# Order and pacing of the first loads, and the banks of the halo rows, in an eight-core encoder layer

## The diff under test

The second halo tile is loaded right behind the first, ahead of the gain row and the identity. The first fold load waits on the queue until the second halo tile has landed; the loads behind it wait until the third has. The third halo tile is turned into banks 0 and 1 instead of 4 and 5, and TensorE no longer waits for the low part of the first before it. On VectorE the low part of the first weights is made behind the low parts of all three halo tiles instead of behind the first; ScalarE's order is written out but stays as it was.

```diff
+EXT_BANK = (4, 6, 0)
...
         ext_load(0)
+        ext_load(1)
         sp.dma_start(g_row[:, :], t["g_mix"]).then_inc(g_ld, 16)
         sp.dma_start(ident[:, :], t["ident"]).then_inc(ident_ld, 16)
-        for e in range(1, ET):
-            ext_load(e)
+        ext_load(2)
         w_load(0)
+        sp.wait_ge(ext_ld[1], 16)
         fold_load(0)
+        sp.wait_ge(ext_ld[2], 16)
         trig_load(0)
         w_load(1)
         fold_load(1)
...
         def ext_hi(e):
             act.wait_ge(etr, e + 1)
-            nc.scalar.activation(xT_hi[...], turned(ZB + 2 * (e % 2))[:, :, 0:EROWS[e]],
+            nc.scalar.activation(xT_hi[...], turned(EXT_BANK[e])[:, :, 0:EROWS[e]],
                                  ACT.Copy).then_inc(ehi, 1)
...
         ext_hi(0)                       # ScalarE
         w_split(0)
-        for e in range(1, ET):
-            ext_hi(e)
+        ext_hi(1)
+        ext_hi(2)
         fold_square(0)
         w_split(1)
...
-            split_lo(xT_lo[:, :, cols], turned(ZB + 2 * (e % 2))[:, :, 0:EROWS[e]], xT_hi[:, :, cols])
+            split_lo(xT_lo[:, :, cols], turned(EXT_BANK[e])[:, :, 0:EROWS[e]], xT_hi[:, :, cols])
...
-        ext_lo(0)                       # VectorE
+        for e in range(ET):
+            ext_lo(e)
         w_split(0)
-        for e in range(1, ET):
-            ext_lo(e)
...
         def ext_turn(e):                # TensorE
             pe.wait_ge(enorm, e + 1)
-            if e >= 2:
-                pe.wait_ge(elo, e - 1)
-            turn_blocks(x_ext[:, e, :], ZB + 2 * (e % 2), EROWS[e]).then_inc(etr, 1)
+            turn_blocks(x_ext[:, e, :], EXT_BANK[e], EROWS[e]).then_inc(etr, 1)
```

More of the change, by code:

```diff
@@ L489, in ext_hi @@
             act.wait_ge(etr, e + 1)
-            nc.scalar.activation(xT_hi[:, :, e * P:e * P + EROWS[e]], turned(ZB + 2 * (e % 2))[:, :, 0:EROWS[e]],
+            nc.scalar.activation(xT_hi[:, :, e * P:e * P + EROWS[e]], turned(EXT_BANK[e])[:, :, 0:EROWS[e]],
                                  ACT.Copy).then_inc(ehi, 1)
@@ L655, in ext_lo @@
             cols = slice(e * P, e * P + EROWS[e])
-            split_lo(xT_lo[:, :, cols], turned(ZB + 2 * (e % 2))[:, :, 0:EROWS[e]], xT_hi[:, :, cols]).then_inc(elo, 1)
+            split_lo(xT_lo[:, :, cols], turned(EXT_BANK[e])[:, :, 0:EROWS[e]], xT_hi[:, :, cols]).then_inc(elo, 1)
         def fold_sum(j, side):
```

## What the kernel has to compute

```python
def reference(x, g_mix, w_in, w_conv, w_fourier, w_pool, pool_scale, w_out,
              g_ffn, w1, w3, w2, g_final):      # x: (1, 2048, 1024), float32
    xn = rmsnorm(x, g_mix[l])
    z = xn @ w_in[l]                            # 3*384 conv, 256 fourier, 384 pool columns
    ...
    y_a = short_gated_conv(b_gate, c_gate, h, w_conv[l])
    y_b = fourier_mix(u_f, w_fourier[l])        # FFT over sequence and head dimension
    y_c = multiscale_pool(u_p, w_pool[l], pool_scale[l])
    y = jnp.concatenate([y_a, y_b, y_c], axis=-1)
    x = x + y @ w_out[l]
    x = x + swiglu(rmsnorm(x, g_ffn[l]), w1[l], w3[l], w2[l])   # 1024 -> 2816 -> 1024
    return rmsnorm(x, g_final)
```

## The kernel as it stood

| | |
|---|---|
| time, median of 3 runs | 324.67 us (322.88 to 338.68) |
| profiled execution | 323.56 us, span of its slowest core 321.8 us |
| spans of the eight cores | 317.3 to 321.8 us |
| PE busy | 301.9 us, 94% of the span |
| VectorE, ScalarE, GpSimd busy | 204.2, 168.8, 16.1 us |
| HBM read | 60.27 MB, mean 191 GB/s over the span |

### One profiled run, no edit

How to read it: one execution, slowest core, us unless ns; L and a number is a source line. 1 busy time by engine, 2 the same in 40 slices (tenths; PEclk the granted TensorE clock), 3 DMA queues, 4 the chain that set the end, 5 groups by cost and what they waited for, 6 DMA issues and landing times.

```text
span 321.8 us, 4089 instructions; the slowest of 8 cores (317.3 to 321.8 us)
## 1 busy us (share of the span) xinstructions
PE 301.9 (94%) x1609; PEld 250.9 (78%) x1609; DVE 204.2 (63%) x250; ACT 168.8 (52%) x257; POOL 16.1 (5%) x33
## 2 busy tenths in 40 slices
PE   8689978999999999899999999999999999999990
PEld 4587755766899887898888888888888888888880
DVE  0765556989786966767666666656566555555335
ACT  3667345795748333575644555455445555553231
POOL 1112112210000000000000000000000000000001
PEclk9999999999999999999999999999999999999997
DMA  6999899967844450816755445444544444510003
GB/s 191 265 299 299 254 329 306 326 210 254 281 196 176 207 196 2 303 64 259 269 216 198 195 171 184 175 183 179 180 173 181 180 182 182 205 53 0 0 2 130
DMA packets 15061, 61.58 MB, mean 191 GB/s; under 512 B 2193, under 2 KB 2577, under 8 KB 12226
## 3 DMA queue, kind: packets, MB, share of 16 engines
q1 hardware_dynamic: 15042, 61.32, 54.5%
HBM read 60.27 MB, written 1.05 MB: 191 GB/s over the span
## 4 chain that ended last, share of the span: by engine, by line
PE 75%; DMA 10%; DVE 7%; ACT 3%; issue 2%; POOL 1%; SPq 0%; DVEq 0%; ACTq 0%
PE ps L997 23%; PE ps L999 12%; PE ps L251 11%; PE ps L250 11%; PE ps L252 10%; DMA xfold<-in_x_fold 8%; PE ps L943 3%; PE ps L977 2%; DMA x_ext<-in_x_ext 2%; ACT junk L438 2%; DVE w_lo L246 1%; DVE eo L665 1%; PE ps L985 1%; PE ps L911 1%; DVE x_ext L644 1%
## 5 line engine op out<-in xcount | busy, mean ns | idle before, releaser
L246 DVE TENSOR_TENSOR w_lo<-w_raw,w_hi 128x1024 fp32r<-128x1024 f32 (+1 forms) x56 | 92.0, 1643 | 48.3 <-ACT w_hi L541 29.8
L997 PE MATMUL ps<-xf,w_hi 128*128 128x512 f32 x320 | 113.8, 398 | 0.0
L999 PE MATMUL ps<-xf,w_lo 128*128 128x256 f32 x320 | 89.8, 281 | 0.0
L997 PEld LDWEIGHTS ps<-xf,w_hi 128*128 128x128 f32 x320 | 60.1, 188 | 14.7
L999 PEld LDWEIGHTS ps<-xf,w_lo 128*128 128x128 f32 x320 | 60.4, 189 | 0.8
L627 ACT ACTIVATE g<-ps 128x256 f32<-128x256 f32 x44 | 16.3, 374 | 49.9 <-PE ps L999 48.5
L533 ACT ACTIVATE w_hi<-w_raw 128x2048 fp32r<-128x2048 f32 x22 | 41.9, 1902 | 0.0
L250 PE MATMUL ps<-xT_hi,w_hi 128*128 128x290 f32 (+2 forms) x96 | 31.9, 333 | 3.9 <-DVE w_lo L246 2.3
L250 PE MATMUL ps<-w_hi,h_hi 128*128 128x512 f32 x88 | 34.5, 392 | 0.0
L251 PE MATMUL ps<-w_lo,h_hi 128*128 128x512 f32 x88 | 34.5, 392 | 0.0
L252 PE MATMUL ps<-w_hi,h_lo 128*128 128x512 f32 x88 | 34.3, 389 | 0.0
(11 more groups left out here) (122 smaller groups left out, 378.1 us busy)
## 6 DMA issues: line engine op xcount, KB each, us to landing
w_raw<-in_w SPq DMA_DIRECT2D x22, 1024.0 KB, 6.1
w_raw<-in_w SPq DMA_DIRECT2D x22, 512.0 KB, 4.0
xfold<-in_x_fold SPq DMA_DIRECT2D x8, 1024.0 KB, 14.2
w_raw<-in_wz SPq DMA_DIRECT2D x12, 512.0 KB, 12.5
wo_raw<-in_wo SPq DMA_DIRECT2D x8, 512.0 KB, 9.6
x_ext<-in_x_ext SPq DMA_DIRECT2D x2, 512.0 KB, 5.3
wfour_raw<-in_wfour SPq DMA_DIRECT2D x2, 512.0 KB, 13.8
xm<-in_x_own SPq DMA_DIRECT2D x1, 1024.0 KB, 11.6
```

Source lines behind the costliest of these rows:

```text
L246: return nc.vector.tensor_tensor(out, whole, hi.bitcast(F32), ALU.subtract)
L997: nc.tensor.matmul(out.rearrange("p n q t -> p (n q t)"), hi[:, k, :], xf[:, k, :, :, :].rearrange("p n q t -> p (n q t)"), start=(k == 0) ...
L999: ins = nc.tensor.matmul(out[:, :, 0, :], lo[:, k, :], xf[:, k, :, 0, :], start=False, stop=(k == KT - 1))
```

## Measured

The edit hardly moved the run time (+0.47%).

The kernel after takes 325.55 us, the median of 20 executions, against 324.62 us for 20 of the kernel before. The ratio is 1.0047 with a 95% interval of 1.0025 to 1.0068: slower by about 1.5 us (0.0047 x 324.62), clear of noise and well within 2%. I had forecast 0.4 us faster. The time lies in the stated range of 321.8 to 326.4 us, which was wide enough for either sign, but it moved the other way.

The account below looks back on a forecast made before the run. Bounds: z(0)'s start, with TensorE nearly always busy from about 18 us, and fold loads on a full queue up to 53 us. z(0) 0.1–0.4 us, squaring at most 0.5, less dry queue: about 0.4 off 324.67, 324.2 us, range 321.8–326.4.

Parts of the forecast that it names:

- TensorE spreads the gain row until 7.82 us: Start of the kernel, before the norms: the spread's end was taken as unchanged at 7.82 us, limiting the second tile's gain.
- the strongest way to a slower kernel: First loads: gain row lands 2 us later, shifting its 3.78 us spread and the norms; fold loads late too; about 326.5 us.
- The landing of the second tile: First loads: second halo tile, squared on landing at 9.29 us before, would land at 6.5 to 7 us, gaining over 2 us.
- the first fold load issued about 3 us later: Load queue: the first fold load, now held by a wait, would be issued about 3 us later than before.
- its pair squared up to 0.5 us earlier: First fold pair: squaring could come 1.5 us earlier, but its load is issued later, so at most 0.5 us was counted.
- the second turning's 1.2 us head start: TensorE before z(0): the second turning would start at 11.23 instead of 12.45 us, winning 1.2 us.
- a gain of 0.1 to 0.4 us: Start of z(0): last low part ready at 17.3 instead of 17.44 us, so z(0) gains 0.1 to 0.4 us.
- a fraction of a microsecond: Load queue: the two waits may leave it dry this long, and later fold loads would pass the delay on.

## Afterwards

### Why the prediction was wrong

**The outcome and its cause.** The kernel after is 0.47% slower (0.25 to 0.68%). The cause is in the loads. Moving the second halo tile ahead of the 4 KB gain row puts that row behind 0.5 MB; TensorE begins to spread it at a mean of 7.20 us instead of 4.39 us, every norm waits for the spread, and `z(0)` starts at 19.60 instead of 17.17 us. That order alone, on the kernel before, brought `z(0)` to 19.33 us and made the kernel 0.58% slower (0.36 to 0.80%). The two waits on the queue are a second cause: alone they cost 0.66% (0.22 to 1.09%), with the DMA moving 0.75 MB per core instead of 1.28 MB from 9 to 13 us. The 0.66% rest on three executions. Either one suffices: with the waits taken out of the kernel after it stayed 0.60% (0.19 to 1.02%) above the kernel before, with the gain row put back in front and the waits kept it was 1.17% (0.70 to 1.65%) above, and with both undone it came back to 0.07% (-0.28 to 0.43%). That within the order it is the gain row's place that counts is shown for the start of `z(0)`: with the second tile ahead of the identity and behind the gain row it was 17.04 us. The time of that kernel, 0.10% above (-0.39 to 0.60%), is too wide to tell it from either; the mean of its eight cores' spans, 319.20 against 319.44 us before, speaks for the gain row, as with the tile ahead of both it was 321.04 against 319.77 us.

**The step that failed.** The prediction kept "TensorE spreads the gain row until 7.82 us" as a fixed term and reckoned everything from there. The diff moves a 0.5 MB load in front of exactly that row. The spread ended near 10.4 us as a mean and at 11.97 us on the slowest core. The case was written down as the strongest way to a slower kernel, with 2 us of delay and 326.5 us; it measured 2.8 us of delay at the start of the spread, and 325.55 us. So the mechanism was seen and put on the wrong side. The rows needed were in the trace before. On core 5 TensorE waited for the gain row, and it came 0.11 us ahead of the first halo tile, which was issued just in front of it:

```profile
4.95 3.77 PE L1021 MATMUL ps<-g_row,ones 1*128 1x512 f32 x4 [0.84 <-DMA g_row<-in_g_mix]
5.06 1.06 ACT L438 ACTIVATE junk<-x_ext 128x1025 bf16<-128x1025 f32 x1 [2.83 <-DMA x_ext<-in_x_ext]
```

So the small load landed about when the big one ahead of it did, and after the change that big one is the second tile. In the kernel after the two again come close together, 8.19 and 8.85 us on the slowest core. The Trainium skill (DMA: Bandwidth & Descriptors, section Queues, rings and completion order) says that one issuing engine has one row of rings and that each DMA engine consumes descriptors in ring order. By that rule the gain row has to wait behind the part of the second tile that its own DMA engine moves, and the trace agrees: the spread began at 7.20 instead of 4.39 us, and the second tile was squared at 7.80 us.

**The landing of the second tile.** The prediction had the second halo tile land at 6.5 to 7 us, a gain of over 2 us; its squaring began at 7.80 us as a mean instead of 8.75 us. A gain of 0.95 us, and worth nothing, since the norms waited for the spread. With the two waits on the queue as the only change it was squared at 9.03 us: the loads held back behind it had not been what kept it. The prediction also had the first fold load issued about 3 us later and its pair squared up to 0.5 us earlier; it was issued 4.4 us later (7.80 against 3.42 us), and squaring began at 17.03 us instead of 15.92 us.

**The order of the work on VectorE.** The prediction put the low part of the weights behind the three low parts, but offset it by the second turning's 1.2 us head start, and came to a gain of 0.1 to 0.4 us. By itself this part loses 0.7 us: from the squaring of the second tile to `z(0)` it took 9.14 us, against 8.42 us. ScalarE still makes the high part of the weights before the second high part. VectorE used to fill that time with the low part of the weights; now it is idle for 0.64 to 0.80 us and has 1.22 us of work left at the end. The free banks, which no run has without the late split, gain nothing in this arrangement: the third turning no longer waits, but the low parts are held by ScalarE. From the first norm to `z(0)` the kernel after takes 9.20 us, without its waits on the queue 9.19 us, and with the order alone, in the old banks, 8.56 us.

**The dry queue.** The prediction let the two waits leave the queue dry for "a fraction of a microsecond". Missing from 9 to 13 us are 0.32 MB as a mean of the cores after (0.96 instead of 1.28 MB), which at the 321 GB/s of before is 1.0 us, and with the waits as the only change 0.53 MB, or 1.7 us.

**Why 2.4 us at `z(0)` became 1.5 us.** In the profiled executions TensorE's idle time between the Fourier turning and the feed-forward layer shrank from 1.86 to 0.55 us, and between `z(0)` and the turning from 0.94 to 0.64 us: before, weights and fold loads came late for a TensorE that was early. On the slowest core of the kernel before they cost 3.58 us from 40 to 57 us, on that of the kernel after nothing. In this pair of executions the mean of the eight spans is 319.7 us for both, so the 2.4 us were made up on the average core, 1.6 us of them by these two stretches and the rest untraced. The 1.5 us stand in the times of the slowest core over all executions. This is read from one execution of each and was not tried by itself. What is also open is why order and waits together cost no more than each alone. Both make the same stretch late, one by late work and one by late data, and a delay of the one may hide the other; no run isolates that. And the kernel with the gain row in front and the waits kept, at 1.17%, rests on three executions; that it is worse than the waits by themselves is not shown, as the intervals overlap.

### What to carry to other kernels

When a load is moved forward, list what now stands behind it, and look first for small loads that something waits for: here the place of 4 KB decided over 2.2 us of the start of `z(0)`. Holding the queue until a landing is no free pacing; the price is the time in which nothing is queued, so it must be read against what the held loads were really taking from the awaited one. And two splits in a row on two engines should keep the same order on both, or the second engine waits with work in hand.

### What the runs showed of the hardware

A 4 KB load issued at 1.65 us behind two of 512 KB landed at 8.15 us on the slowest core, 6.50 us on its way, when the same load issued at 1.20 us behind one of them was there by 4.04 us. The waits on the queue did not bring the load in front of them in earlier: 9.03 against 8.75 us. Around and after the first held load's issue at a mean of 7.8 us in the kernel after and 9.0 us with the waits alone, the cores loaded at a mean of 195 and 133 GB/s from 9 to 11 us, where the kernel before loaded at 322 GB/s. And the granted clock was 1.00 (2.4 GHz, the upper of its two levels) on the slowest core after in every stretch up to 135 us, yet the matmuls of `z(0)` followed each other at 0.25 us from 21.20 to 25.4 us, and later ones of the same shape at 0.14 us; before them TensorE had been idle for 3.10 us. On the slowest core before it was the same, 0.25 us from 17.59 to 20.5 us behind an idle time of 1.67 us.
